# Reading spilled gates back after one wait, one tile ahead, in a two-layer mixer kernel

**Trace summary.** The page is one execution under the profiler, slowest core; times in us unless marked ns, Lnnn a source line. Parts: engine busy times, 40 slices in busy tenths (PEclk is TensorE's granted clock), DMA queues, the critical chain, the costliest instruction groups (busy, mean ns, idle before and its releaser), DMA issues.

```text
span 3785.2 us, 52991 instructions
## 1 busy us (share of the span) xinstructions
PE 3676.2 (97%) x21220; PEld 2984.3 (79%) x21220; DVE 1858.1 (49%) x2424; ACT 867.2 (23%) x1344; POOL 2272.2 (60%) x2188
## 2 busy tenths in 40 slices
PE   5999999999999999999999999999999999999998
PEld 4887788887787788887887677888878876778886
DVE  5644753244744853124653564523475445653334
ACT  3332210004232210003422532000243225220002
POOL 3513878786513877775556356777755553667774
PEclk9999999999999999999999999999999999999998
DMA  4323444442223443332224133333322321323332
GB/s 188 90 88 102 159 151 141 119 148 78 76 88 99 150 149 108 97 98 78 75 88 119 51 101 83 97 96 97 106 68 69 115 89 54 108 84 97 96 97 75
DMA packets 191907, 385.55 MB, mean 102 GB/s; under 512 B 21424, under 2 KB 21552, under 8 KB 190000
## 3 DMA queue, kind: packets, MB, share of 16 engines
q1 hardware_dynamic: 169488, 337.72, 30.2%
q10 hardware_dynamic: 22176, 44.45, 3.4%
HBM read 361.11 MB, written 20.97 MB: 101 GB/s over the span
## 4 chain that ended last, share of the span: by engine, by line
PE 85%; DVE 10%; ACT 3%; DMA 1%; issue 1%; SPq 0%; ACTq 0%; DVEq 0%
PE psum L433 18%; PE psum L434 17%; PE psum L435 17%; PE psum L498 3%; PE psum L499 3%; PE psum L500 3%; PE psum L457 2%; PE psum L458 2%; PE psum L465 2%; PE psum L520 2%; PE psum L968 1%; PE psum L993 1%; PE psum L617 1%; PE psum L605 1%; PE psum L624 1%
## 5 line engine op out<-in xcount | busy, mean ns | idle before, releaser
L2355 POOL TENSOR_TENSOR w_lo<-raw,w_hi 128x512 fp32r<-128x512 f32 x1080 | 1487.4, 1377 | 326.0 <-ACT w_hi L1133 238.1
L2352 POOL TENSOR_SCALAR w_hi<-raw 128x512 fp32r<-128x512 f32 x1054 | 750.6, 712 | 1135.7 <-DMA raw<-weight_chunks 1132.5
L433 PE MATMUL psum<-in_hi,w_hi 128*128 128x512 f32 x1872 | 742.4, 397 | 2.2 <-ACT gv L1394 1.2
L434 PE MATMUL psum<-in_lo,w_hi 128*128 128x512 f32 x1872 | 730.1, 390 | 0.0
L435 PE MATMUL psum<-in_hi,w_lo 128*128 128x512 f32 x1872 | 729.9, 390 | 0.0
L433 PEld LDWEIGHTS psum<-in_hi,w_hi 128*128 128x128 f32 x1872 | 352.6, 188 | 87.2 <-issue 11.1
L434 PEld LDWEIGHTS psum<-in_lo,w_hi 128*128 128x128 f32 x1872 | 352.5, 188 | 77.7 <-issue 6.2
L435 PEld LDWEIGHTS psum<-in_hi,w_lo 128*128 128x128 f32 x1872 | 352.3, 188 | 73.7
L498 PE MATMUL psum<-in_hi,w_hi 128*128 128x512 f32 x576 | 252.6, 439 | 0.0
L499 PE MATMUL psum<-in_lo,w_hi 128*128 128x512 f32 x576 | 225.5, 391 | 0.0
L500 PE MATMUL psum<-in_hi,w_lo 128*128 128x512 f32 x576 | 225.4, 391 | 0.0
(11 more groups left out here) (425 smaller groups left out, 6795.8 us busy)
## 6 DMA issues: line engine op xcount, KB each, us to landing
raw<-weight_chunks SPq DMA_DIRECT2D x1080, 256.0 KB, 2.6
ada_col<-ada_slabs SPq DMA_DIRECT2D x80, 512.0 KB, 4.1
spill<-gate_st ACTq DMA_DIRECT2D x58, 256.0 KB, 2.7
ada_at<-ada_slabs SPq DMA_DIRECT2D x8, 1024.0 KB, 15.8
gin<-spill ACTq DMA_DIRECT2D x32, 256.0 KB, 3.3
mgs<-spill ACTq DMA_DIRECT2D x32, 256.0 KB, 2.9
sml<-small ACTq DMA_DIRECT2D x4, 1024.0 KB, 5.1
spill<-nt ACTq DMA_DIRECT2D x14, 256.0 KB, 2.5
```

Of the source, the lines that this page charges most:

```text
L433: pe.matmul(bank[:], wh, hi[:, i, :], start=(i == 0), stop=False)
L434: pe.matmul(bank[:], wh, lo[:, i, :], start=False, stop=False)
L2352: ins = ts(w_hi[:, slot, :], raw[:, slot, :], 1.0, 1.0, ALU.mult, ALU.mult)
L2355: ins = tt(w_lo[:, slot, :], raw[:, slot, :], w_hi[:, slot, :].bitcast(F32), ALU.subtract)
```

**Old kernel.**

- median of 3 runs: 3789.81 us (3787.0 to 3792.74)
- time of the profiled execution: 3787.0 us
- span of the profiled execution: 3785.2 us
- PE busy: 3676.2 us (97%)
- DVE busy: 1858.1 us (49%)
- ACT busy: 867.2 us (23%)
- POOL busy: 2272.2 us (60%)
- chain that ended last: PE 85%, DVE 10%, ACT 3%, DMA 1%, issue 1%
- mean granted TensorE clock: 0.988
- `gin<-spill` transfers: 32 of 256 KB, median 3.3 us from issue to landing

**Reference program.**

```python
# first_block, for each of its two layers (D = 1024, SEQ = 512)
br_gate = jax.nn.sigmoid(p[..., N_SHIFT + D_POOL:N_IN]).reshape(B, S, 2, D)
y_a, v_first = rwkv7_time_mix(...)
y_b = multiscale_pool(z_pool, pool_w[l], pool_scale[l])
mixed = br_gate[:, :, 0] * (y_a @ proj_a[l]) + br_gate[:, :, 1] * (y_b @ proj_b[l])
x = x + gt1 * (mixed @ w_out[l])
```

**Modification.** Before, the gate pairs of tiles 0 and 1 are requested between the evacuations of the pool tiles, each after a wait for the store of its own `gb` tile. From tile 2 on, pair m is requested once both products of tile m - 2 are read, and its sigmoid follows in the same step.

After, nothing is requested in the pool loop. The 1 MB load of `sml` is issued right after that loop, then come the last gate stores, then one wait for the store of the layer's last gate. A loop over nine steps then requests pair m and afterwards opens pair m - 1. From m = 2 on the request waits for the split of tile m - 2 (`mx`).

```diff
-            def gates_back(l, m):
-
-                act.wait_ge(sem("gate_out"), count("gate_out", ("gb", l, m)))
-                gate_back(gin[m % 2][:, 0, :], ("ga", l, m))
-                gate_back(gin[m % 2][:, 1, :], ("gb", l, m))
-
@@
                     ins.then_inc(bank_read(job), 1)
                     act.wait_ge(bank_read(job), turn(job))
-                    if d in (1, 2):
-                        gates_back(l, d - 1)
-
+
+                load_small(*((1, 0) if l == 0 else (0, 1)))
                 gates_before(("pa", l, 0), gate_st)
-                gate_open(gin[0][:], ("gb", l, 0))
-                gate_open(gin[1][:], ("gb", l, 1))
-                load_small(*((1, 0) if l == 0 else (0, 1)))
-                for m in range(2, DT):
-
-                    act.wait_ge(*moved(("pb", l, m - 2)))
-                    gates_back(l, m)
-                    gate_open(gin[m % 2][:], ("gb", l, m))
+                act.wait_ge(sem("gate_out"), count("gate_out", ("gb", l, DT - 1)))
+                for m in range(DT + 1):
+                    if m < DT:
+                        if m >= 2:
+
+                            act.wait_ge(sem("split_ready"), count("split_ready", ("mx", l, m - 2)))
+                        gate_back(gin[m % 2][:, 0, :], ("ga", l, m))
+                        gate_back(gin[m % 2][:, 1, :], ("gb", l, m))
+                    if m:
+                        gate_open(gin[(m - 1) % 2][:], ("gb", l, m - 1))
```

**Effect.** The edit cost 0.55% of the run time.

| | before | after |
|---|---|---|
| median (6 runs each, side by side) | 3787.61 us | 3807.16 us |
| ratio after / before | | 1.0055, 95% interval 1.004 to 1.007 |
| span of the profiled execution | 3785.2 us | 3800.0 us |
| PE busy | 3676.2 us | 3676.5 us |
| first `pa` matmul to first `wo` matmul, layer 0 | 43.52 us | 54.37 us |

The kernel became 0.55% slower, some 20 us. TensorE runs the same matmuls in the same order. The two mixing stages, measured from the first `pa` to the first `wo` matmul, grow by 10.85 and 10.02 us, and 0.97 us more is lost when `wo` waits for the last tile in layer 1. That is 21.8 us.

The account below looks back on a forecast made before the run. TensorE was taken to set the mixing stage's pace; 10 us of first stalls plus two times 7 us for the serial loop made about 24 us, so 3814 us, 8 times in 10 between 3801 and 3825 us.

Parts of the forecast that it names:

- serial loop: Mixing stage, ScalarE and VectorE: a turn of 6.7, perhaps 6.2 us against TensorE's 5.44; two times 7 us charged.
- TensorE sets the pace of the mixing stage: Mixing stage before the change: 12 matmuls take 2.72 us, a tile 5.44 us, with no wait.
- The late first pair: Start of each layer's mixing stage: gates land late behind the 1 MB load; stalls of 6 us (layer 0) and 4 us (layer 1).
- The table load: Layer 0, first pair's opening: with the sigmoid (1.06 us) it perhaps moves the pair from 442 to 444; no size of its own.
- the pair's transfer: Layer 0: the first pair lands 3.5 us after the last gate store, at 442 after 438.5.
- hidden by `wo`: End of the mixing stage: `wo` needs the last tile only at its eighth block, hiding 1 to 2 us of the loop's loss.
- seven turns: Serial loop in the mixing stage: seven turns lose some 5 to 9 us.
- the requests that left the pool loop: Pool loop: moving requests out gives nothing, since ScalarE waits there anyway.
- strongest rival: Mixing stage: early store, bank slack, requests ahead removing ScalarE's DMA waits; 3788 us. Chances: faster 0.02, within 0.2% 0.04.

**Why the prediction was right.**

**Main cause.** The changed kernel takes about 20 us more (ratio 1.0055, interval 1.004 to 1.007), mainly because the first gate pair of each layer is requested behind a 1 MB load and so opened too late. With the late first requests alone and the old loop the kernel took 12 us more than before (ratio 1.0032). The rest is a serial loop between ScalarE and VectorE, in which the request for gate pair m waits until VectorE has split tile m - 2, and the opening of pair m - 1 stands behind that request: with this loop alone and early first requests the kernel took 7.6 us more (ratio 1.0020). With the first requests early and each later request waiting for the read of the `pb` product instead of the split, nothing was left (ratio 0.9990, and the stages within 0.15 us of before).

**What bounds the stage.** The prediction said that TensorE sets the pace of the mixing stage, at 5.44 us a tile without a wait. It holds: the change left TensorE's matmuls and their order alone, and the whole loss in the stages shows as waits of TensorE and slow matmuls behind them.

**The late first pair.** The prediction put the last gate store and the first requests behind the 1 MB load, and expected waits of 6 and 4 us ahead of the job that reuses the first PSUM bank, 10 in all. Measured: 7.6 and 3.0 us, 10.6 in all; the misses of the two layers have opposite signs, and in two other kernels with the same late requests layer 0's wait was 5.7 and 4.6 us. The route held too. Behind the 1 MB load the store of layer 0 took 6.85 us from its issue to the release of the requests. With the load moved into the mixing stage it took 2.05 us and the wait fell from 7.6 to 1.65 us. In layer 1, where the store is out early, the prediction let the load delay the pair alone: its sigmoid started 6.04 us after the request, and 3.42 us with the load moved. The table load, which the prediction added with a "perhaps", ran while the pair was still under way (1.28 us from 441.11, the sigmoid at 443.98) and cost nothing; the sigmoid started 4.75 us after the first request, where 3.5 was put down for the pair's transfer. "DMA: Bandwidth & Descriptors" in the Trainium skill, under queues, rings and completion order, says that ScalarE's DMAs share one row of rings, and that each DMA engine takes up the descriptors of a ring in order. The 6.85 and 2.05 us agree.

**A term that was left out.** The prediction counted the wait only. Behind the 7.6 us of idle TensorE ran ten matmuls some 0.43 us apart instead of 0.23, at a granted clock of 0.50 (445.87 to 450.28), that is 1.2 of the 2.4 GHz. The 12 matmuls of that job took 4.88 us instead of 2.72, 2.2 us more in layer 0. In layer 1, behind its 3.0 us, the granted clock was 0.70 over 4.7 us, and 15 matmuls took 4.85 us instead of 3.40 at the full pace of 0.227 us each, 1.4 us more. That is 3.6 us for both.

**The serial loop.** The prediction made a turn of it 6.2 to 6.7 us, by the request, the opening and VectorE's work, and charged 14 us for both layers. The mechanism and the turn hold: in the changed kernel the six turns that stand behind a request took 5.4 to 7.8 us, 6.3 in the mean of both layers, with early first requests one took 6.79 us, and when the request waited for the read of `pb` again, turns were 5.44 us and no later wait was left in the stage. The 14 us were too high. In the changed kernel the waits behind the first one sum to 0.6 us in layer 0 and 5.3 us in layer 1. Counted by the starts of the matmuls, with the slower restart behind each wait, they cost 7.5 us, and with the loop as the only cost the whole was 7.6 us. Two things made the term too high, and a third, which the prediction did not see, made turns short where the first wait had been long.

- The prediction took 7 us a layer, the middle of its 5 to 9, and left out the 1 to 2 us that it had itself put down as hidden by `wo`. With its own turn of 6.2 us, seven turns lose 5.3 us, and less 1.5 us that gives 3.8 us a layer, 7.6 for both.
- It counted seven turns, but the last opening has no request ahead of it. VectorE's last tile began 3.8 us after the one before it in layer 0 and 4.6 us in layer 1, and not 6.2.
- A wait of TensorE buys fast turns. During the 7.6 us GpSimd split the chunks that it had and then waited 8.09 us for the next one, so from 445 to 450.6 it was busy 0.58 of 5.6 us. VectorE's cast and subtraction then took 0.43 and 0.69 us, where beside a busy GpSimd they took up to 1.41 and 1.67. The next two turns were 5.4 us. VectorE's timeline of the changed kernel, layer 0, behind the first wait:

```profile
445.12 1.41 DVE L1850 TENSOR_TENSOR mt<-gin,psum 128x512 f32<-128x512 f32 x2 [12.25 <-ACT gin L1163]
446.57 0.69 DVE L1852 TENSOR_TENSOR mt<-mt,mt 128x512 f32<-128x512 f32 x1
447.30 0.43 DVE L1629 CAST mx_hi<-mt 128x512 fp32r<-128x512 f32 x1
447.76 0.69 DVE L1631 TENSOR_TENSOR mx_lo<-mt,mx_hi 128x512 fp32r<-128x512 f32 x1
450.54 1.41 DVE L1850 TENSOR_TENSOR mt<-gin,psum 128x512 f32<-128x512 f32 x2 [2.09 <-ACT gin L1163]
```

From 445.12 to 450.54 the turn is 5.42 us, TensorE's own pace. In layer 1 of the same execution, with the subtraction back at 1.66 us, a turn took 6.69 us (1323.91 to 1330.60).

That the sum came out near is in part luck, as the misses have opposite signs. By the starts of the matmuls the first waits cost 10.9 us instead of 10, the slow clock 3.6 instead of nothing, and the loop 7.5 instead of 14. That is 22.0 us where the prediction had 24, against 21.8 us by the stages and 20 us between the medians. The time of 3807 us is 7 us below the 3814 forecast.

**What gave nothing.** The prediction expected no gain from the requests that left the pool loop. From the start of ScalarE's first evacuation of a pool tile to the end of its last took 5.28 us before and 5.33 after in layer 0, and 5.34 and 4.82 in layer 1, so at most 0.5 us; no run tested it alone. Its strongest rival held that requests one tile ahead would pay. With the first requests early, the later ones behind the read of `pb` and the opening one tile behind, the stages were 43.51 and 45.35 us, as before. ScalarE's waits for DMA of up to 7 us a pair in the kernel before were off the path that sets the end: TensorE did not wait for them.

**What to carry to other kernels.**

A prefetch that goes one step further ahead helps only where its wait is on the path; first look at what the steady stage's slowest engine waits for, and when the first buffer must be ready. Ahead of such a stage keep large loads out of the queue in which its first small transfer, and the store that the transfer waits for, have to pass. If an engine that works in order both frees a buffer for one tile and opens another, add its work to the consumer's: here 0.81 + 1.06 us and a wait on the last step of the tile, instead of on the last read of the buffer, made turns of up to 7.8 us in a pipeline whose slowest engine needs 5.44.

**What the runs showed of the hardware.**

- TensorE's clock fell to half behind short idle times. After 7.6 us of idle ten matmuls started some 0.43 us apart, and after 5.7 us the granted clock was 0.50 over the next 5.5 us. Behind 3.0 us it was 0.70 over the next 4.7 us. Behind waits of 1 us, and behind ones of 2.3 and 2.65 us in two other kernels, no such run of slow matmuls was seen.
- A store of 256 KB took 6.85 us from its issue to the release of what waited for it behind a 1 MB load on the same queue (5.5 and 5.2 us in two other kernels), and 2.05 us without the load ahead.
- VectorE's `fp32r` cast of 128x512 took 0.43 to 1.41 us and its subtraction 0.69 to 1.67 us. In the mixing stages of all seven traces (112 of each) every slow one lay beside work of GpSimd, and every one with GpSimd idle took 0.43 or 0.69 us; beside GpSimd some were slow and some not. Its multiplications that read PSUM stayed at 0.69 us.
